# First expert matrices in two transfers of 32 KB rows for nine pairs, expert constants split ahead of the residual adds

## What was changed

The w1 of the pairs 6 to 14 (the thirteenth to the thirtieth expert) comes in two transfers of four tiles, with rows of 32 KB, on semaphores of its own. To allow this, w1 lies in HBM as two blocks of four tiles for every expert; the other pairs read halves of these rows, still 16 KB each. w2 stays as it was. One 1 MB transfer (tile 6 of the first expert's w1) moves from before the biases' transfers to behind them. ScalarE's split of the biases moves behind its first square of the residual, and VectorE's behind its first two residual adds. TensorE waits for the coarser transfers at every fourth tile, and its loop over the pairs is divided.

```diff
@@ the queue of SyncE
+                def load_w1_wide(j, a):
+
+                    for i in range(KT // WIDE_TILES):
+                        k = WIDE_TILES * i
+
+                        sp.wait_ge(w1_used[a], (j + PAIRS * c) * KT + (k + WIDE_TILES))
+                        sp.dma_start(w1_of[a][:, k:k + WIDE_TILES, :], expert_w1[ds(j * 2 + a, 1), i, :, :].rearrange("a p (k n) -> p (a k) n", k=WIDE_TILES)).then_inc(w1_wide_in[a][i], 16)
...
                     sp.wait_ge(y_mm, KT)
-                    first_w1(0, 6, 1)
                     sp.dma_start(rw_sb, rows(router_w[0])).then_inc(router_in, 16)
...
                         sp.dma_start(b2_sb[rows_g, :],
                                      expert_b2[0].rearrange("e (h n) -> e h n", h=2)[:, i, :]).then_inc(landed, 16)
+                    first_w1(0, 6, 1)
                     load_w2(0, 0)
...
                 with sp.Fori(AHEAD, PAIRS - 1) as j:
-                    load_w1(j, 0)
+                    load_w1_wide(j, 0)
                     load_w2(j - 1, 1)
-                    load_w1(j, 1)
+                    load_w1_wide(j, 1)
                     load_w2(j, 0)
@@ ScalarE
-            act.wait_ge(gate_mm, KT)
-            act.wait_ge(b_in_low, 64)
-            upper(b_up[LOWS, :], b_sb[LOWS, :]).then_inc(b_up_ready, 1)
-            act.wait_ge(b_in_up, 64)
-            upper(b_parts[UPS, :], b_sb[UPS, :]).then_inc(b_up_ready, 1)
             for i in range(2):
                 for t in range(TT):
+                    if (i, t) == (0, 1):
+                        act.wait_ge(gate_mm, KT)
+                        act.wait_ge(b_in_low, 64)
+                        upper(b_up[LOWS, :], b_sb[LOWS, :]).then_inc(b_up_ready, 1)
+                        act.wait_ge(b_in_up, 64)
+                        upper(b_parts[UPS, :], b_sb[UPS, :]).then_inc(b_up_ready, 1)
@@ TensorE, gate_up
-                    if k % W1_TILES == 0:
+                    fine, wide = landed
+                    if fine is None and k % WIDE_TILES == 0:
+
+                        pe.wait_ge(w1_wide_in[a][k // WIDE_TILES], wide * 16 + 16)
+                    if wide is None and k % W1_TILES == 0:
@@ VectorE
-            dve.wait_ge(b_up_ready, 1)
-            lower(b_parts[LOWS, :], b_sb[LOWS, :], b_up[LOWS, :]).then_inc(b_low_ready, 1)
             dve.wait_ge(rb_in, 16)
             x1_add(0, 0)
             x1_add(1, 0)
+            dve.wait_ge(b_up_ready, 1)
+            lower(b_parts[LOWS, :], b_sb[LOWS, :], b_up[LOWS, :]).then_inc(b_low_ready, 1)
             x1_add(0, 1)
+            dve.wait_ge(b_low_ready, 1)
             x1T_out(0, 0)
```

More of the change, by code:

```diff
@@ L46 @@
 AHEAD = 6
+WIDE_TILES = 4
+WIDE_PAIRS = PAIRS - 1 - AHEAD
+FINE_PAIRS = PAIRS - WIDE_PAIRS
 WARM = 10
@@ L249, in build @@
         held_in = sem("held_in")
+        w1_wide_in = [[sem(f"w1{'ab'[a]}_wide_in{i}") for i in range(KT // WIDE_TILES)] for a in range(2)]
         tail_in = [sem(f"tail_in{i}") for i in range(len(TAIL))]
@@ L341, in load_w1 @@
                         sp.wait_ge(w1_used[a], (j + PAIRS * c) * KT + (k + W1_TILES))
-                        sp.dma_start(w1_of[a][:, k:k + W1_TILES, :], expert_w1[ds(j * 2 + a, 1), i, :, :].rearrange("a p (k n) -> p (a k) n", k=W1_TILES)).then_inc(w1_in[a][i], 16)
+                        sp.dma_start(w1_of[a][:, k:k + W1_TILES, :], expert_w1[ds(j * 2 + a, 1), k // WIDE_TILES, :, k % WIDE_TILES * 2 * FF:(k % WIDE_TILES + W1_TILES) * 2 * FF].rearrange("a p (k n) -> p (a k) n", k=W1_TILES)).then_inc(w1_in[a][i], 16)
                 def first_w1(a, k, tiles):
-                    i, at = k // W1_TILES, k % W1_TILES * 2 * FF
-                    sp.dma_start(w1_of[a][:, k:k + tiles, :], expert_w1[a, i, :, at:at + tiles * 2 * FF].rearrange("p (k n) -> p k n", k=tiles)).then_inc(w1_in[a][i], 16)
+                    i, at = k // W1_TILES, k % WIDE_TILES * 2 * FF
+                    sp.dma_start(w1_of[a][:, k:k + tiles, :], expert_w1[a, k // WIDE_TILES, :, at:at + tiles * 2 * FF].rearrange("p (k n) -> p k n", k=tiles)).then_inc(w1_in[a][i], 16)
                 def load_w2(j, a, chunks=range(W2_CHUNKS)):
@@ L1006, in _, with gate_up @@
             bias(1, 0)
-            def gate_up(pair, a, biased=False, between=None):
+            def gate_up(pair, a, landed, biased=False, between=None):
                 e = pair * 2 + a
@@ L1021, in gate_up @@
                         pe.wait_ge(xT_ready, pair * 2 + (k // (KT // 2) + 1))
-                    if k % W1_TILES == 0:
+                    fine, wide = landed
+                    if fine is None and k % WIDE_TILES == 0:
+                        pe.wait_ge(w1_wide_in[a][k // WIDE_TILES], wide * 16 + 16)
+                    if wide is None and k % W1_TILES == 0:
                         i = k // W1_TILES
-                        pe.wait_ge(w1_in[a][i], pair * 16 + (32 if (a, i) in SPLIT and not (biased and i == 0) else 16))
+                        pe.wait_ge(w1_in[a][i], fine * 16 + (32 if (a, i) in SPLIT and not (biased and i == 0) else 16))
                     for s, dst in enumerate((GATE, UP)):
@@ L1071, in expert_y, with fine, wide, two_experts @@
                     last.then_inc(w2_used, 1)
-            def two_experts(j, c, last):
+            def fine(n, c):
+                return n + FINE_PAIRS * c, None
+            def wide(n, c):
+                return None, n + WIDE_PAIRS * c
+            def two_experts(j, c, w1_now, w1_next, last=False):
                 pair = j + PAIRS * c
@@ L1081, in two_experts @@
                 pe.wait_ge(up_ready, pair * 2 + 1)
-                gate_up(pair, 1, between=lambda: begin_y(pair, 0))
+                gate_up(pair, 1, w1_now, between=lambda: begin_y(pair, 0))
                 if not last and not early:
@@ L1090, in two_experts @@
                     pe.wait_ge(up_ready, pair * 2 + 2)
-                    gate_up(pair + 1, 0, between=lambda: begin_y(pair, 1))
+                    gate_up(pair + 1, 0, w1_next, between=lambda: begin_y(pair, 1))
                 expert_y(j, 1, c, last)
@@ L1111, in experts @@
                     pe.wait_ge(up_ready, pair * 2)
-                gate_up(pair, 0, biased=isinstance(c, int))
+                gate_up(pair, 0, fine(0, c), biased=isinstance(c, int))
                 if isinstance(c, int):
[L1114 to L1117, removed]
+                    two_experts(0, c, fine(0, c), fine(1, c))
+                with pe.Fori(1 if isinstance(c, int) else 0, AHEAD - 1) as j:
+                    two_experts(j, c, fine(j, c), fine(j + 1, c))
+                two_experts(AHEAD - 1, c, fine(AHEAD - 1, c), wide(0, c))
+                with pe.Fori(0, WIDE_PAIRS - 1) as n:
+                    two_experts(n + AHEAD, c, wide(n, c), wide(n + 1, c))
+                two_experts(PAIRS - 2, c, wide(WIDE_PAIRS - 1, c), fine(AHEAD, c))
+                two_experts(PAIRS - 1, c, fine(AHEAD, c), None, last=True)
             experts(0)
@@ L1553 @@
     arrays, args = {}, []
-    tiled = {"expert_w1": (W1_CHUNKS, W1_TILES), "expert_w2": (W2_CHUNKS, W2_TILES)}
+    tiled = {"expert_w1": (KT // WIDE_TILES, WIDE_TILES), "expert_w2": (W2_CHUNKS, W2_TILES)}
     for name in _INS:
```

## The computation

```python
x = x + merged @ w_o[l]
h2 = rms_norm(x, norm2_g[l])
x = x + moe(h2, router_w[l], router_b[l], expert_w1[l], expert_b1[l], expert_w2[l], expert_b2[l])

# in moe, for the tokens xb of one expert e:
hm = xb @ w1[e] + b1[e]                       # w1[e] is 1024 x 2048
gate = jnp.minimum(hm[:, :1024], 7.0)
up = jnp.clip(hm[:, 1024:], -7.0, 7.0)
y = ((up + 1.0) * gate * sigmoid(1.702 * gate)) @ w2[e] + b2[e]   # w2[e] is 1024 x 1024
```

## Where the time went without the edit

| what | value |
|---|---|
| time, median of 3 | 1109.27 us (1108.73 to 1111.18) |
| profiled execution, its own time | 1110.75 us |
| its span | 1108.7 us |
| TensorE matmul busy | 1039.8 us (94%) |
| VectorE, ScalarE busy | 313.7 us (28%), 141.1 us (13%) |
| bytes read from HBM | 430.83 MB, 390 GB/s over the span |
| chain that ended last | PE 69%, DMA 25%, DVE 3% |
| idle of TensorE before the w2 matmuls (L1070), for transfers | 27.0 us |
| idle of TensorE before the w1 matmuls (L1029), for transfers | 14.5 us |

### One profiled run, no edit

How to read it: one execution, slowest core, us unless ns; L and a number is a source line. 1 busy time by engine, 2 the same in 40 slices (tenths; PEclk the granted TensorE clock), 3 DMA queues, 4 the chain that set the end, 5 groups by cost and what they waited for, 6 DMA issues and landing times.

```text
span 1108.7 us, 12931 instructions
## 1 busy us (share of the span) xinstructions
PE 1039.8 (94%) x5144; PEld 481.9 (43%) x5144; DVE 313.7 (28%) x649; ACT 141.1 (13%) x244; POOL 15.9 (1%) x49
## 2 busy tenths in 40 slices
PE   8999999999999998989999999898989898989896
PEld 5888984533434342424343434242424242424232
DVE  5776533312121212121212121212122121312112
ACT  2366312100000000000000000000000000000000
POOL 1101000000000000000000000000000000000000
PEclk9999999999999999989999999999999999999999
DMA  8815958999999999999999999999999999999996
GB/s 325 282 33 208 334 231 329 350 430 427 427 429 428 427 430 429 427 417 406 433 427 429 430 427 427 430 429 428 429 429 428 428 430 427 429 429 427 428 429 253
DMA packets 46332, 432.25 MB, mean 390 GB/s; under 512 B 5185, under 2 KB 14434, under 8 KB 21346
## 3 DMA queue, kind: packets, MB, share of 16 engines
q1 hardware_dynamic: 46306, 431.90, 93.4%
HBM read 430.83 MB, written 1.05 MB: 390 GB/s over the span
## 4 chain that ended last, share of the span: by engine, by line
PE 69%; DMA 25%; DVE 3%; SPq 1%; ACT 1%; issue 1%; POOL 0%; ACTq 0%; DVEq 0%
PE bank L1029 27%; DMA W<-in_expert_w 21%; PE bank L1070 17%; PE bank L770 7%; PE bank L991 5%; PE bank L1099 5%; DMA W1B<-in_expert_w 3%; PE bank L800 1%; PE bank L1039 1%; PE bank L746 1%; SPq L379 1%; PE bank L916 1%; DVE OT L1477 1%; PE bank L924 1%; PE bank L901 1%
## 5 line engine op out<-in xcount | busy, mean ns | idle before, releaser
L1070 PE MATMUL bank<-W,W1B 128*64 128x512 f32 x976 | 222.3, 605 | 27.1 <-DMA W<-in_expert_w 27.0
L1029 PE MATMUL bank<-W1B,HT 128*64 128x512 f32 x1024 | 229.6, 597 | 14.5 <-DMA W1B<-in_expert_w 14.5
L1029 PE MATMUL bank<-W,HT 128*64 128x512 f32 x1024 | 227.0, 595 | 0.1
L1458 DVE TENSOR_SCALAR HT<-bank 128x512 f32<-128x512 f32 x32 | 22.1, 692 | 476.7 <-PE bank L1029 476.7
L1070 PEld LDWEIGHTS bank<-W,W1B 128*64 128x64 f32 x976 | 68.2, 139 | 168.9 <-issue 125.5
L1029 PEld LDWEIGHTS bank<-W1B,HT 128*64 128x64 f32 x1024 | 69.5, 137 | 157.1 <-issue 127.9
L1029 PEld LDWEIGHTS bank<-W,HT 128*64 128x64 f32 x1024 | 70.6, 137 | 138.1 <-issue 134.2
L1477 DVE COPY OT<-bank 64x512 f32<-64x512 f32 x32 | 21.9, 683 | 181.4 <-PE bank L1070 181.4
L1099 PE MATMUL bank<-OT,YB 128*128 128x512 f32 x128 | 58.7, 601 | 13.3 <-DVE OT L1477 13.3
L991 PEld LDWEIGHTS bank<-W1B,H 128*128 128x128 f32 x480 | 54.7, 192 | 12.2 <-issue 12.2
L681 ACT ACTIVATE W1B<-bank 128x512 f32<-128x512 f32 x31 | 18.5, 597 | 311.0 <-PE bank L1039 311.0
(11 more groups left out here) (214 smaller groups left out, 733.8 us busy)
## 6 DMA issues: line engine op xcount, KB each, us to landing
W<-in_expert_w SPq DMA_DIRECT2D x125, 2048.0 KB, 24.2
W1B<-in_expert_w SPq DMA_DIRECT2D x62, 2048.0 KB, 29.5
W<-in_w_in SPq DMA_DIRECT2D x8, 1024.0 KB, 11.9
W1B<-in_expert_w SPq DMA_DIRECT2D x7, 1024.0 KB, 6.7
W<-in_w_in SPq DMA_DIRECT2D x2, 2048.0 KB, 17.4
W<-in_w_o SPq DMA_DIRECT2D x2, 2048.0 KB, 12.9
W1B<-in_w_in SPq DMA_DIRECT2D x1, 2048.0 KB, 24.3
HELD_W<-in_expert_w SPq DMA_DIRECT2D x1, 2048.0 KB, 14.0
```

Source lines behind the costliest of these rows:

```text
L1029: last = pe.matmul(dst[g * CH:(g + 1) * CH, :], xT[:, k, a * CH:(a + 1) * CH], w1_of[a][:, k, at:at + 512], start=False, stop=True, skip_g ...
L1070: last = pe.matmul((LAST_Y if tail else YP)[i * CH:(i + 1) * CH, :], (last_actT if tail else actT)[:, q, g * CH:(g + 1) * CH], src[:, k, 5 ...
L1458: dve.tensor_scalar(gate_sb, GATE[:, :], LIMIT, None, ALU.min).then_inc(gate_ready, 1)
```

## Measured

Change in run time: -0.43%.

| | before | after |
|---|---|---|
| median, 8 runs each | 1110.65 us (1108.73 to 1113.60) | 1106.11 us (1105.17 to 1107.26) |
| ratio after to before | | 0.9957, 95% interval 0.9946 to 0.9968 |
| span of the profiled execution | 1108.7 us | 1103.6 us |
| packets of all transfers | 46332 | 41153 |

The kernel is 4.5 us (0.43%) faster. The two profiles differ by 5.1 us. Pairs are counted from 0, so that pair 4 is the fifth; an "addition" of a pair is the group of matmuls that adds it to the output.

What follows compares the result with a forecast made beforehand. The prediction took the transfers to bound the kernel from the first pair on. It summed 1109.3 less 1.3 (start) less 2.7 (longer rows) to 1105.3 us, and predicted 1105.5 us, range 1102.5 to 1108.8.

Steps and rivals of the forecast that it cites:

- The price of a row: Wide w1 transfers: 9 ns per row beside its bytes; 32 rows fewer per engine and pair save 0.3 us, nine pairs 2.7.
- That the transfers bound the kernel from the first pair on: All pairs: transfers set the pace from the first pair; a steady pair takes 58.72 us at 428.6 GB/s.
- The cost of coarse landings: Gate and up: TensorE waits up to 3 us in each, using idle time spent before w2; counted as zero.
- The start: First transposes of the residual: their 1.33 us wait for an add behind the split of the biases goes, saving 1.3 us.
- The split of the biases: At the start: moving the 1 MB transfer lands the biases about 2.4 us sooner, which only makes the split safe.
- That a shift at the start reaches the end: Transfer stage: TensorE's progress lets the first pair's transfers go, so the whole stage starts 1.3 us sooner.
- The way to a slower kernel: Wide pairs: longer waits lower TensorE's clock, use up about 5 us slack, add 0.7 us a pair: 1114 us; slower 0.08.

Runs made afterwards that it cites:

- 8 KB rows: Against the start alone: w1 of pairs 6 to 14 in the same four transfers, two rows of 8 KB per partition for one of 16 KB; 1114.35 us.
- the start alone: Against the kernel before: biases' transfers ahead of the 1 MB one, both splits behind the first adds, w1 still in four transfers of 16 KB rows; 1109.33 us.

## Looking back

### Why the prediction held, and what was mis-sized

The main cause of the 4.5 us is two gains that add up. Fewer, longer rows move the same bytes faster: with the two coarse transfers kept but their rows cut back to 16 KB, a steady pair went from 58.46 back to 58.74 us, and from the addition of pair 4 to that of the last pair (pairs counted from 0) the kernel took 2.4 us more. And TensorE reaches the first expert 1.7 us sooner in the profile; that part alone took the kernel from 1111.22 to 1109.33 us. The coarse transfers with rows of 32 KB alone took it to 1108.22 us.

- **The price of a row.** The prediction drew a line through the durations of 2 KB and 16 KB rows, read 9 ns per row beside its bytes, and expected 0.3 us a pair, 2.7 us over nine. It held. A steady pair got 0.27 us shorter (58.73 to 58.46), and 8 KB rows made it 0.61 us longer. Beside kernels with the same transfers, that is 8.8 ns a row from 16 to 32 KB and 9.5 ns from 16 to 8 KB. The w2 transfer of 24.23 us that TensorE waits for every 58.72 us was rightly read as the sign of a stage bound by transfers; TensorE's own wait for it was only 1.24 us.
- **That the transfers bound the kernel from the first pair on.** This was too wide, and did no harm. The pairs 1, 2, 5 and 6 of the kernel before took 53.2 us each without a wait of TensorE for a transfer, while the transfers went on at 419 to 429 GB/s. Waits for transfers set the pace in the pairs 3 and 4 and from pair 7 on. Between these stretches, at 515 to 518 us, the rate fell to 222 and 197 GB/s for 1.3 us each: SyncE waited there until TensorE had used the w2 tiles, and asked for the next ones at 515.49 us, 512.46 in the kernel after. So the 3.03 us that TensorE was ahead by then passed into the transfers whole.
- **The cost of coarse landings.** The prediction said that half a w1 landing at once makes TensorE wait up to 3 us in each gate and up, that this only uses idle time spent before w2, and counted zero. The waits moved as said, and each wait of a wide pair was 0.3 to 1.8 us: before w1 from 14.6 to 31.8 us in all, before w2 from 27.1 to 9.2, the sum from 41.7 to 41.0. Zero may be a little too low: between two kernels that differ in the coarse transfers alone, with the same rows, pair 7 is 1.5 us longer with them and the last pair 1.0 us shorter, net 0.5 us in one profile of each. Their medians don't show it (1108.54 us with them, 1109.33 without). The gain of the coarse part from pair 4 on was 2.0 us (611.4 to 609.4) where 2.7 was summed.
- **The start.** The prediction took away 1.33 us of idle time ahead of the first transposes. It sized this too small: the profile shows 1.74 us at the first w1 matmul. The transposes begin 1.50 us sooner (180.43 for 181.93) and take 1.04 us for 1.26, because before the change the second add ended while the first ones ran. With this part alone the w1 matmuls began 1.13 us sooner, but that execution was 0.60 us late ahead of the changed lines; counted from there the part is worth 1.73 us in it too. The split of the biases began 2.35 us sooner (175.53 for 177.88), forecast as 2.4. Whether the move of the 1 MB transfer behind the biases is needed at all was not tried by itself.
- **That a shift at the start reaches the end.** Held: with the start alone the last pair's addition stood 1.58 us sooner and a pair still took 58.73 us.
- **The way to a slower kernel.** The forecast was that waits in the middle of gate and up would lower TensorE's granted clock and use up its slack. The first half of it happened in two pairs, the second didn't. The windows of the kernel after (us, busy and count of each engine, granted clock, transfer share, GB/s):

```profile
663.00:721.00 58.00, 52.67 (x248) 21.36 (x248) 12.75 (x26) 3.92 (x7) 0.00 (x0) 1.00 1.00 430
721.00:780.00 59.00, 54.30 (x249) 21.77 (x249) 12.76 (x26) 3.91 (x7) 0.00 (x0) 0.97 1.00 431
780.00:838.00 58.00, 54.28 (x248) 21.76 (x248) 12.75 (x26) 3.92 (x7) 0.00 (x0) 0.97 1.00 431
```

The slower matmuls follow a wait in the middle of gate and up. The same place in one of these pairs and in a later one, from TensorE's timeline:

```profile
721.52 8.78 PE L1046 MATMUL bank<-W,HT 128*64 128x512 f32 x32 [1.80 <-DMA W<-in_expert_w]
838.49 7.09 PE L1046 MATMUL bank<-W,HT 128*64 128x512 f32 x32 [1.81 <-DMA W<-in_expert_w]
```

TensorE is busy 1.6 us longer in each of the two, of its two later waits in the pair (0.98 and 1.67 us) the first is gone and the second 1.03 us long, and the transfers run on at 431 GB/s: the pair stays at 58.4 to 58.5 us. A wait as long left the clock at 1.00 in the other pairs; what decides it stays open. In the kernel before, all pairs from pair 5 on had a clock of 1.00.

One part of the profiles' 5.1 us is not explained by the change. Between the additions of the pairs 3 and 4 the kernel before takes 60.07 us (428.86 to 488.93) and the kernel after 58.71 (427.19 to 485.90). The first wide transfer is asked for only at 485.79 us. Most of it lies in 32 w2 matmuls behind a wait for their transfer, 9.99 us before and 8.75 after. The windows show a lower clock before:

```profile
450.00:490.00 40.00, 35.40 (x155) 12.61 (x154) 7.11 (x15) 2.69 (x5) 0.00 (x0) 0.91 1.00 420
```

and after:

```profile
448.00:487.00 39.00, 34.53 (x158) 12.69 (x157) 7.39 (x16) 2.69 (x5) 0.00 (x0) 0.96 1.00 423
```

The kernel with the start alone took 60.1 us for this pair (427.36 to 487.44) and the one with 8 KB rows, which does the same work up to there, 59.0 us (426.42 to 485.39). So this 1.3 us isn't tied to one part of the change; it may be chance, and stays open. The parts that are explained are 1.7 us at the start and 2.0 us from pair 4 on, 3.7 of the profiles' 5.1. That the forecast 1105.5 us lies so near the measured 1106.11 is in part luck: it counted 4.0 us down from 1109.3, and the kernel before measured 1110.65 over eight runs.

The Trainium skill, page "DMA: Bandwidth & Descriptors", section "Where 436 GB/s comes from", gives 435.2 GB/s as the ceiling of the transfers into SBUF. The means of the pairs stay below it and come nearer with longer rows: 25.17 million bytes in 59.34, 58.74 and 58.46 us are 424, 428 and 431 GB/s.

The same page of the Trainium skill, section "Why small descriptors are slow (HBM only)", names a fixed overhead per packet and holds joining consecutive descriptors worth it only up to 256 B. A fixed price is what the runs show too. Here longer rows still paid: 0.28 us a pair between rows of 16 and 32 KB.

### What to carry to other kernels

Where a long stage is bound by its transfers, count rows as well as bytes: two row sizes in one trace gave the price of a row here, and it held from 2 KB to 32 KB. Make the rows longer where the consumer has slack to wait for a coarser landing; a consumer without slack was not tried here. The 1.7 us saved ahead of such a stage were still there at its end (1.6 us), and 1.6 us more of TensorE's time in a pair with waits for transfers cost nothing.

When a profile of one part of a change shows less than the whole did, look first whether it was already late ahead of the changed lines.

### What the runs showed of the hardware

- A row had a fixed price of about 9 ns on its DMA engine, as estimated from the times of a pair: 9.5 ns from 16 to 8 KB, 8.8 ns from 16 to 32 KB, and 9 ns by the line from 2 to 16 KB.
- Four transfers fewer in a pair, with their completions (192 to 129 small packets in 59 us), gained nothing: 58.73 and 58.74 us a pair.
- Where the landings were coarse, TensorE had fewer and longer idle times in a pair (1.81, 0.98, 1.67 and 0.52 us, for 0.64, 0.20, 1.24, 1.25 and 1.24 before). The granted clock was then 0.97 in two of the pairs and 1.00 in the others. Which pairs are hit differs from kernel to kernel: the one with two transfers of 16 KB rows had 0.97 in 719 to 780 us and 1.00 in 780 to 838.
